# Layer 0's attention reordered: band own, index halo, band halo, index own

## The chip, the cores and the metric

The kernel runs on the 8 NeuronCores of one Trainium2 chip. Every core runs the same program on its own 128 frames of the prompt and recomputes what it needs of the frames before them; no core talks to another. The metric is device time in microseconds, of the slowest core. Engines are named as in the profile: PE (matrix products), DVE (vector), ACT (activation), POOL (GpSimd), SP (issues the loads).

## The reference, cut to what matters

Two layers of a streaming encoder. Layer 0 mixes two kinds of attention and concatenates their heads; layer 1 has a third kind; each layer ends with a SwiGLU block. Only layer 0's attention is touched by the change.

```python
# layer 0, A: sparse attention. An indexer scores all admissible keys,
score = einsum('btns,btn->bts', relu(einsum('btnd,bsd->btns', iq, ik)), iw)
sel_score, sel = top_k(where(admissible, score, -inf), topk)   # topk = 256
# softmax attention of 8 query heads on the selected keys (gathered k, v)
# layer 0, B: band attention. Each 64-frame chunk attends to itself and the 8
# chunks before it, with a learned bias per head and relative distance:
logits = q @ k.T * HEAD_DIM ** -0.5 + rel_bias[clip(k_pos - q_pos)]
p = softmax(where(valid, logits, -inf));  out = p @ v
mix = concatenate([out_a, out_b]) @ w_out_even
```

## The kernel before, in words

Each core holds eight slots of 128 frames: its own tile (slot 7), the halo tile in front of it (slot 6), and the older slots that serve as keys. In layer 0 it computes the attention of two query tiles, own (t = 0) and halo (t = 1), for both kinds. That makes four jobs: `B 0` (band own), `B 1` (band halo), `A 1` (index halo), `A 0` (index own). A job has four steps of two heads each, so the attention of layer 0 has 16 steps. `PLANS` holds the order of the jobs; `plan.first[j]` is the first step of the j-th job in that order.

All five engines run through the steps in the same order, each with its own list of work, written out by hand; semaphores join them. In step n:

- PE makes the logits of step n into two PSUM banks (line 746; head h waits until DVE has read the same bank of step n - 1), then the products with the values of step n - 2 (line 791), then the transposes of the probabilities of step n - 1 (line 774).
- DVE adds the mask and takes the row maximum (`mask_logits`, line 1631) into a buffer in `L`. For a band job the added tile is one that POOL has made of mask and bias; for an index job it is the mask that the search has left in `score`. `L` has four places of 640 columns in a band job and three of 1024 in an index job; `wait_logits_free` keeps a place until the head that used it has been transposed. After that, DVE does some operations of the search.
- ACT copies the transposes of step n - 1 into `PT` (line 1082), does the exponentials of step n (line 1066), some operations of its own search, and in steps 8 to 11 rounds one chunk of the output projection's weights to `w_hi` (line 401).
- POOL adds bias and mask for the two heads of a band step (lines 1259 and 1260, called `biased`), and in steps 8 to 11 makes the remainder `w_lo` of the chunk that ACT has just rounded (line 406, four pieces of 512 columns). In one step the bias stands ahead of the weights.

The search finds, for each query row, the 256th largest score bit by bit. `SEARCH` is one list of 145 small DVE operations: 114 for the halo tile (`HALO_ITEMS`), then 31 that finish the own tile. A bit is three operations: count, reached, bound. Six operations close a search: above, left, equal, scan, choose, mask. The own tile's upper bits and its first lower bits are searched by ACT (`OWN_SEARCH`, 26 items; a count item is three activations). The operations are dealt out by tables: `ITEMS_AFTER` and `OWN_AFTER` say how many follow each unit of the input projection, `ITEMS_PER_STEP` and `OWN_PER_STEP` how many follow each attention step. The item `merge 0` of DVE's list joins the two: it waits for ACT's `distance` item, and ACT's first lower count waits for it. Where an index job begins, DVE does whatever is left of that tile's search before the job's first logits.

Layer 0's input projection is a loop over 26 units of 24 matrix products; PE turns the result of unit u - 2 (line 640) after unit u, once DVE has finished it.

The kernel's lines that the change touches, and what calls them:

Of the kernel before, what the change touches and what calls it, by code (L numbers as in the profile page):

```python
# [24 lines left out]
P = 128  # L25
# [103 lines left out]
SEARCH += bits_of(1, True, range(15, -1, -1)) + [("floor", 1, None), ("distance", 1, None), ("merge", 1, None)]  # L129
SEARCH += bits_of(1, False, range(15, 8, -1)) + [("merge", 0, None)] + bits_of(1, False, range(8, -1, -1)) + finals_of(1)  # L130
OWN_MERGED = 1 + SEARCH.index(("merge", 0, None))
HALO_ITEMS = len(SEARCH)
SEARCH += [("take_over", 0, None)] + bits_of(0, False, range(OWN_LATE - 1, -1, -1)) + finals_of(0)
ITEMS_AFTER = {12: 4, 13: 4, 14: 6, 15: 3, **{u: 10 for u in range(16, 22)}, 22: 3, 23: 3, 24: 3}
ITEMS_PER_STEP = 5

OWN_SEARCH = [("count", True, b) for b in range(15, -1, -1)] + [("floor", None, None), ("distance", None, None)]
OWN_SEARCH += [("count", False, b) for b in range(15, OWN_LATE - 1, -1)]
OWN_AFTER = {13: 1, 14: 1, 15: 1, **{u: 2 for u in range(16, 22)}, 22: 3}
OWN_PER_STEP = 1  # L140
OWN_DISTANCE = 3 * 16 + 3
# [45 lines left out]

PLANS = [Plan([Job("B", 0), Job("B", 1), Job("A", 1), Job("A", 0)], 1, 2), Plan([Job("C", 0), Job("C", 1)], 2, 3)]


def build(nc, a):
    ctx = ExitStack()
    with ctx:
# [71 lines left out]
        L = z("L", [P, 3 * 1024], 38)  # L265
        added = [z(f"added{i}", [P, 640], kb) for i, kb in enumerate((102, 76, 58, 55, 104.5))]
        PT = z("PT", [P, 2048], 50)
        inv, y = z("inv", [P, 8, HD], 58), z("y", [P, 512], 60)
        c_mask = z("c_mask", [P, 2, 256], 62)
        flags_, mask_cum = z("flags", [P, 1024], 12, BF16), z("mask_cum", [P, 1024], 108)  # L270
        own_flags, own_signs = z("own_flags", [P, 1024], 112, mybir.dt.uint8), z("own_signs", [P, 512], 112, I32)
        halo_signs = z("halo_signs", [P, 512], 12, I32)

# [76 lines left out]
        def logits_of(job, n, h):  # L350
# [5 lines left out]
            return L[:, c:c + job.width]  # L356

        def added_of(m):

            return added[m] if m < 5 else added[(3, 4, 0)[m % 3]]  # L360

        def wait_logits_free(eng, plan, n, h):

            job, s = plan.jobs[plan.steps[n][0]], asem[0]
            m, b_heads = 2 * n + h, 2 * plan.first[2]
            before = m - 4 if job.kind == "B" else max(m - 3, b_heads - 1)
            if before >= 0:
                eng.wait_ge(s.pt_mm, plan.probs_moved(before // 2, before % 2))
# [188 lines left out]
        def _(sp):  # L557
# [38 lines left out]
            for i in range(OUT[0], UP[0]):  # L596
                load_chunk(sp, i)
            b_steps = PLANS[0].first[2]
            sp.wait_ge(asem[0].qk_mm, 2 * b_steps)
            sp.dma_start(x[:], a["x_own"]).then_inc(x_in, 16)  # L600
# [16 lines left out]
        def _(pe):  # L617
# [101 lines left out]
            def attention(layer):  # L719
# [3 lines left out]
                def logits(n):  # L723
# [9 lines left out]
                    if n == (4 if layer else plan.first[2]):  # L733
                        pe.wait_ge(tr_out, count_units(turned, layer, len(UNITS[layer]) - 1))
# [90 lines left out]
            def out_project(layer, n):  # L825
# [3 lines left out]
                heads_made = heads_kept if layer else s.o_lo  # L829
                pe.wait_ge(heads_made, (2, n_groups - 1)[layer])  # L830

# [74 lines left out]
        def _(act):  # L906
# [135 lines left out]
            def attention(layer):  # L1042
# [52 lines left out]
                for n in range(n_steps + plan.tail):  # L1095
# [11 lines left out]
                    if layer == 0:  # L1107
                        own_items(OWN_PER_STEP if n < plan.first[2] - 1 else len(OWN_SEARCH))
                    if out_chunk_at(layer, n) is not None:
# [59 lines left out]
        def _(pool):  # L1169
# [69 lines left out]
            def biased(plan):  # L1239

                def add_bias(n):
# [5 lines left out]
                    for h in range(2):  # L1247
                        m, head, far = 2 * n + h, 2 * i + h, 640 - NB + 1
                        if m == 1:
                            pool.wait_ge(piece_mm, len(PIECES))  # L1250
                        elif m in (2, 3):
                            pool.wait_ge(unit_mm, len(UNITS[0]))
                        elif m == 4:
                            pool.wait_ge(tr_mm, count_units(turned, 0, len(UNITS[0]) - LATE))
                        elif m >= 5:
                            pool.wait_ge(s.logit, m - 4 if m == 5 else m - 2)
                        buf = added_of(m)
# [57 lines left out]
        def _(dve):  # L1315
# [28 lines left out]
            def topk_item(k):  # L1344
# [8 lines left out]
                if k:  # L1353
                    dve.wait_ge(topk_step, k)
                sc, flags, cum, b_ = score[:, t, 0:w], flags_[:, 0:w], mask_cum[:, 0:w], bound[:, ts]
                if what in ("sign", "key"):
# [224 lines left out]
            def attention(layer):  # L1581
# [25 lines left out]
                def mask_logits(n):  # L1607
# [14 lines left out]
                    for h in range(2):  # L1622
# [3 lines left out]
                        if job.kind == "B":  # L1626
                            dve.wait_ge(s.add, m + 1)
                            add = added_of(m)[:, :]
                        else:
                            add = score[:, job.t, 0:w]  # L1630
# [302 lines left out]
```

## Time and profile before

| | |
|---|---|
| Median of 2 runs | 807.13 us (806.58 to 807.67) |
| The profiled execution | 810.77 us, span of its slowest core (core 0) 809.0 us |
| Spans of the other cores | 798.1 to 801.0 us |
| Mean granted clock of TensorE | 0.908 on core 0, 0.911 to 0.922 on the others |
| Busy, core 0 | PE 720.7 us (89%), DVE 512.6 (63%), POOL 494.6 (61%), ACT 414.9 (51%) |
| Layer 0's attention, core 0 | from 200.7 us (first masked logits) to 313.3 us (first product of the output projection) |

The page of the profile shows one execution on its slowest core. A row of a timeline is the start in us, the duration in us, engine, line, operation, output and inputs, the number of instructions that were merged into the row, and in brackets the engine's idle time before it and what ended that. Line 1631 is the masked logits of one head, so two such rows make a step.

### The profile page before, as it was taken

To read this page: it belongs to the slowest core of one execution; us is meant where nothing else is said; L and a number is where in the kernel's file an instruction comes from. 1 tells how busy PE (TensorE), PEld (TensorE's weight loads), DVE (VectorE), ACT (ScalarE), POOL (GpSimd) and SP (SyncE) were. 2 spreads that over 40 slices of the span, in tenths; PEclk is the share of its full clock that TensorE was granted. 3 is DMA by queue.
4 is the path that set the end of the run, shared out by engine and by line. 5 is a ranking of instruction groups with operands and counts; after the bars stand their busy time and mean duration, and the time that the engine had idled before them with its cause. 6 is when DMAs were issued, how large, how long until landed. Compare 5 with 4: busy or idle time off the path is not lost.

```text
span 809.0 us, 12117 instructions; the slowest of 8 cores (798.1 to 809.0 us)
## 1 busy us (share of the span) xinstructions
PE 720.7 (89%) x4402; PEld 613.4 (76%) x4402; DVE 512.6 (63%) x1032; ACT 414.9 (51%) x688; POOL 494.6 (61%) x508
## 2 busy tenths in 40 slices
PE   1996999999889599899999999997866769999998
PEld 1995646887656367688888888886644669999998
DVE  2764487998876942865556544445763386999742
ACT  5732456773789554643443334442367255655442
POOL 2578512546853700677777777768342357999884
PEclk9998999999889889988888888888967589999999
DMA  7934700026002100544445335465121125876672
GB/s 221 294 121 152 272 1 1 27 80 239 1 26 71 62 2 23 210 183 178 157 160 189 122 130 179 156 211 172 49 99 60 53 105 194 271 251 208 200 248 70
DMA packets 21627, 110.09 MB, mean 136 GB/s; under 512 B 2880, under 2 KB 5184, under 8 KB 12480
## 3 DMA queue, kind: packets, MB, share of 16 engines
q1 hardware_dynamic: 19552, 107.68, 39.3%
q10 hardware_dynamic: 2016, 1.64, 0.6%
q8 instruction: 35, 0.57, 0.3%
q14 instruction: 24, 0.20, 0.1%
HBM read 107.02 MB, written 2.29 MB: 135 GB/s over the span
## 4 chain that ended last, share of the span: by engine, by line
PE 73%; DVE 7%; ACT 7%; issue 3%; POOL 2%; DVEq 0%; POOLq 0%; ACTq 0%
PE bank L822 14%; PE s_banks L822 13%; PE bank L823 6%; PE s_banks L823 6%; PE s_banks L671 4%; PE s_banks L673 4%; PE s_banks L672 4%; PE s_banks L746 4%; PE bank L791 3%; ACT w_hi L401 3%; PE bank L774 3%; PE bank L650 2%; PE s_banks L821 2%; ACT PT L1082 1%; PE bank L821 1%
## 5 line engine op out<-in xcount | busy, mean ns | idle before, releaser
L406 POOL TENSOR_TENSOR w_lo<-raw,w_hi 128x320 fp32r<-128x320 f32 (+5 forms) x328 | 347.5, 1088 | 173.9 <-ACT w_hi L401 172.0
L401 ACT ACTIVATE w_hi<-raw 128x2048 fp32r<-128x2048 f32 (+3 forms) x102 | 175.3, 1719 | 171.7 <-PE s_banks L821 71.4
L822 PE MATMUL s_banks<-xg_hl,w_hi 128*128 128x512 f32 (+1 forms) x420 | 140.5, 389 | 10.8 <-DVE x L1666 10.8
L406 DVE TENSOR_TENSOR w_lo<-raw,w_hi 128x768 fp32r<-128x768 f32 (+5 forms) x92 | 111.6, 1213 | 60.8 <-ACT w_hi L401 60.8
L823 PE MATMUL s_banks<-xg_hl,w_lo 128*128 128x256 f32 (+1 forms) x420 | 112.9, 269 | 0.0
L822 PE MATMUL bank<-h_hl,w_hi 128*128 128x512 f32 (+1 forms) x336 | 108.6, 385 | 0.0
L822 PEld LDWEIGHTS s_banks<-xg_hl,w_hi 128*128 128x128 f32 x420 | 85.0, 202 | 19.5 <-issue 11.3
L671 PE MATMUL s_banks<-w_hi,act_hi 128*128 128x512 f32 (+1 forms) x192 | 76.3, 397 | 22.8 <-POOL w_lo L406 22.1
L823 PE MATMUL bank<-h_hl,w_lo 128*128 128x256 f32 (+1 forms) x336 | 89.3, 266 | 0.0
L823 PEld LDWEIGHTS s_banks<-xg_hl,w_lo 128*128 128x128 f32 x420 | 85.9, 204 | 1.2
L672 PE MATMUL s_banks<-w_hi,act_lo 128*128 128x512 f32 (+1 forms) x192 | 72.7, 379 | 0.0
L673 PE MATMUL s_banks<-w_lo,act_hi 128*128 128x512 f32 (+1 forms) x192 | 72.7, 379 | 0.0
L822 PEld LDWEIGHTS bank<-h_hl,w_hi 128*128 128x128 f32 x336 | 66.8, 199 | 7.1
L823 PEld LDWEIGHTS bank<-h_hl,w_lo 128*128 128x128 f32 x336 | 67.7, 201 | 0.4
L671 PEld LDWEIGHTS s_banks<-w_hi,act_hi 128*128 128x128 f32 x192 | 38.5, 201 | 38.3 <-issue 28.4
L822 PE MATMUL bank<-xg_hl,w_hi 128*128 128x512 f32 (+1 forms) x196 | 64.5, 385 | 0.0
L823 PE MATMUL bank<-xg_hl,w_lo 128*128 128x256 f32 (+1 forms) x196 | 52.1, 266 | 0.0
L1365 DVE TENSOR_SCALAR_CACHE_REDUCE flags<-score,ranking 128x896 bf16<-128x896 int16 (+2 forms) x40 | 46.9, 1172 | 1.3
L1210 POOL TENSOR_SCALAR head_rstd<-head_ss,tok_eps 128x8 f32<-128x8 f32 (+2 forms) x24 | 8.1, 339 | 64.3 <-DVE head_ss L1402 63.6
L1300 POOL TENSOR_TENSOR h_hl<-f_h,h_hl 128x256 fp32r<-128x256 f32 (+1 forms) x44 | 45.8, 1043 | 0.0
L1082 ACT ACTIVATE PT<-bank 128x512 f32<-128x512 f32 (+1 forms) x72 | 34.1, 541 | 21.0 <-PE bank L774 20.9
L673 PEld LDWEIGHTS s_banks<-w_lo,act_hi 128*128 128x128 f32 x192 | 38.2, 199 | 5.5
(207 smaller groups left out, 1492.1 us busy)
## 6 DMA issues: line engine op xcount, KB each, us to landing
raw<-in_w SPq DMA_DIRECT2D x66, 1024.0 KB, 5.8
raw<-in_w SPq DMA_DIRECT2D x32, 704.0 KB, 4.4
x_stage<-in_x_slots SPq DMA_DIRECT2D x8, 512.0 KB, 7.2
raw<-in_w SPq DMA_DIRECT2D x2, 656.0 KB, 11.9
consts<-in_consts SPq DMA_DIRECT2D x1, 1033.5 KB, 14.8
bias<-in_bias SPq DMA_DIRECT2D x1, 1028.0 KB, 7.3
score<-in_a_mask SPq DMA_DIRECT2D x1, 1024.0 KB, 5.0
kT_b<-in_cache_b_kT SPq DMA_DIRECT2D x1, 1024.0 KB, 9.9
```

Of the source, the lines that this page charges most:

```text
L401: act.activation(w_hi[i % RING][:, 0:w], raw[i % RING][:, 0:w], ACT.Copy).then_inc(hi_made, 1)
L406: return eng.tensor_tensor(w_lo[i % RING][:, c0:c1], raw[i % RING][:, c0:c1], w_hi[i % RING][:, c0:c1].bitcast(F32), ALU.subtract)
L671: pe.matmul(out, x_hi(k), hi, start=(k == 0), stop=False)
L672: pe.matmul(out, x_lo(k), hi, start=False, stop=False)
L673: mm = pe.matmul(out, x_hi(k), lo, start=False, stop=(k == KT - 1))
L746: mm = pe.matmul(dst[:, c:c + w], query(job, pair, r), keys(job, pair, r, c // P, w), start=True, stop=True)
L774: mm = pe.transpose(pt_bank(no)[:, P * m:P * m + q], src[0:q, :], ident[0:q, 0:q])
L822: pe.matmul(out[:, 0:2 * n], hi, x_hl[:, :, 0:n], start=first, stop=False)
L823: return pe.matmul(out[:, 0:n], lo, x_hl[:, 0, 0:n], start=False, stop=False)
L1082: act.activation(dst, src, ACT.Copy).then_inc(s.pt_out, 1)
L1300: pool.tensor_tensor(h_hl[:, u, 1, 0:n], f_h[:, u % 2, 0:n], h_hl[:, u, 0, 0:n].bitcast(F32), ALU.subtract).then_inc(h_lo_made, 1)
L1365: ins = dve.tensor_scalar(flags, src, b_, None, ALU.is_ge, ALU.add, accum_out=at_least[:, ts])
```

## The change

The jobs stand in the order B 0, A 1, B 1, A 0. What follows from it in the code:

- The halo search ends before step 4 (before: step 8), the own search before step 12 as it did. DVE does 7 search operations after each of steps 0 to 3 and 4 after each of steps 4 to 11 (`STEP_ITEMS`); before, 5 after each of steps 0 to 11, with 0 after some and the rest ahead of step 12. `merge 0` stands one bit earlier in the list.
- ACT does three items instead of two after units 16, 18 and 20, and two instead of one per attention step. Those after unit 22 are then three lower counts, where a count, floor and distance stood.
- The bias for the band halo is added in steps 8 to 11. It uses two new buffers (`added5` in the first half of `band_mask`'s place, `added6` in that of the halo's flags) and the buffer in `PT`'s upper end; new waits go with them. The own tile's flags move to a place of their own.
- `wait_logits_free` now drains `L` at every change of job: the first heads of a job wait until the last head of the job before it has been transposed.
- SP's load of `x` waits for the logits of step 11 (before: step 7), since the band halo's keys lie in its place. Behind it on SP's queue stand the first two chunks of the SwiGLU block.
- `out_chunk_at` is not touched: its steps are still 8 to 11.

```diff
-SEARCH += bits_of(1, False, range(15, 8, -1)) + [("merge", 0, None)] + bits_of(1, False, range(8, -1, -1)) + finals_of(1)
+SEARCH += bits_of(1, False, range(15, 9, -1)) + [("merge", 0, None)] + bits_of(1, False, range(9, -1, -1)) + finals_of(1)
-ITEMS_PER_STEP = 5
+STEP_ITEMS = [7, 4, 4, 0]
-OWN_AFTER = {13: 1, 14: 1, 15: 1, **{u: 2 for u in range(16, 22)}, 22: 3}
-OWN_PER_STEP = 1
+OWN_AFTER = {13: 1, 14: 1, 15: 1, **{u: 3 - u % 2 for u in range(16, 22)}, 22: 3}
+OWN_PER_STEP = 2
-PLANS = [Plan([Job("B", 0), Job("B", 1), Job("A", 1), Job("A", 0)], 1, 2), Plan([Job("C", 0), Job("C", 1)], 2, 3)]
+PLANS = [Plan([Job("B", 0), Job("A", 1), Job("B", 1), Job("A", 0)], 1, 2), Plan([Job("C", 0), Job("C", 1)], 2, 3)]
-        added = [z(f"added{i}", [P, 640], kb) for i, kb in enumerate((102, 76, 58, 55, 104.5))]
+        added = [z(f"added{i}", [P, 640], kb) for i, kb in enumerate((102, 76, 58, 55, 104.5, 33, 12))]
+        ADDED = (0, 1, 2, 3, 4, 0, 3, 4, 5, 6, 5, 6, 3, 5, 6, 3)
         def wait_logits_free(eng, plan, n, h):
-            m, b_heads = 2 * n + h, 2 * plan.first[2]
-            before = m - 4 if job.kind == "B" else max(m - 3, b_heads - 1)
+            before = max(m - (4 if plan.jobs[j].kind == "B" else 3), 2 * plan.first[j] - 1)
...
-            sp.wait_ge(asem[0].qk_mm, 2 * b_steps)
+            sp.wait_ge(asem[0].qk_mm, 2 * PLANS[0].first[3])
...
                     if layer == 0:
-                        own_items(OWN_PER_STEP if n < plan.first[2] - 1 else len(OWN_SEARCH))
+                        own_items(OWN_PER_STEP if n < plan.first[1] - 1 else len(OWN_SEARCH))
...
                         elif m >= 5:
-                            pool.wait_ge(s.logit, m - 4 if m == 5 else m - 2)
+                            last_use = max([x for x in range(m) if ADDED[x] == ADDED[m]], default=7)
+                            if m == 9:
+                                pool.wait_ge(topk_step, HALO_ITEMS)
+                            pool.wait_ge(s.logit, last_use + 1 + (8 if last_use >= 8 else 0))
+                        if ADDED[m] == 3 and m >= 8:
+                            pool.wait_ge(s.pv_mm, plan.first[2])
...
-                        for j, done in ((2, HALO_ITEMS), (3, len(SEARCH))):
+                        for j, done in ((1, HALO_ITEMS), (3, len(SEARCH))):
...
-                        topk_items(min(ITEMS_PER_STEP, HALO_ITEMS - items[0]) if n < plan.first[2] else ITEMS_PER_STEP)
+                        topk_items(min(STEP_ITEMS[plan.steps[n][0]], (HALO_ITEMS if n < plan.first[1] else len(SEARCH)) - items[0]))
```

How the instructions stand, at two places. First POOL's list in the attention, from the last bias of band halo to the third weight chunk, before (`added` are the bias tiles, `w_lo` the weights' remainders, `o_hl` the finished heads):

```order
L1259 TENSOR_SCALAR added0_113<-band_mask_111,bias_110 128x384
L1260 TENSOR_TENSOR added0_113<-band_mask_111,bias_110 128x256
L1259 TENSOR_SCALAR added3_116<-band_mask_111,bias_110 128x384
L1260 TENSOR_TENSOR added3_116<-band_mask_111,bias_110 128x256
L406 TENSOR_TENSOR w_lo0_79<-raw0_71,w_hi0_75 128x512 x4
L406 TENSOR_TENSOR w_lo1_80<-raw1_72,w_hi1_76 128x512 x4
L1272 TENSOR_TENSOR o_hl1_128<-y_120,o_hl1_128 128x4x128
L406 TENSOR_TENSOR w_lo2_81<-raw2_73,w_hi2_77 128x512 x4
```

In the change the same engine has, from the bias of step 8 to that of step 10:

```order
L1270 TENSOR_SCALAR added5_118<-band_mask_111,bias_110 128x384
L1271 TENSOR_TENSOR added5_118<-band_mask_111,bias_110 128x256
L1270 TENSOR_SCALAR added6_119<-band_mask_111,bias_110 128x384
L1271 TENSOR_TENSOR added6_119<-band_mask_111,bias_110 128x256
L413 TENSOR_TENSOR w_lo0_79<-raw0_71,w_hi0_75 128x512 x4
L1270 TENSOR_SCALAR added5_118<-band_mask_111,bias_110 128x384
L1271 TENSOR_TENSOR added5_118<-band_mask_111,bias_110 128x256
L1270 TENSOR_SCALAR added6_119<-band_mask_111,bias_110 128x384
L1271 TENSOR_TENSOR added6_119<-band_mask_111,bias_110 128x256
L413 TENSOR_TENSOR w_lo1_80<-raw1_72,w_hi1_76 128x512 x4
L1270 TENSOR_SCALAR added3_116<-band_mask_111,bias_110 128x384
L1271 TENSOR_TENSOR added3_116<-band_mask_111,bias_110 128x256
```

Before, all band bias stood ahead of all four chunks; now the bias of steps 9, 10 and 11 stands behind the chunk of the step before it.

Second, ACT's list from unit 22 to unit 23 of the projection, in the change (`own_flags` begins a count item, `p_sq` are the squares of a unit, of which DVE makes the norm):

```order
L956 ACTIVATE p_sq_95<-s_banks0 128x512
L938 DMA out_bv<-v_b_103 128x512
L997 ACTIVATE own_flags_126,ranking_70<-score_100,ranking_70 128x1024
L1000 ACTIVATE ranking_70<-ranking_70 128x1
L1002 ACTIVATE ranking_70<-ranking_70 128x1
L997 ACTIVATE own_flags_126,ranking_70<-score_100,ranking_70 128x1024
L1000 ACTIVATE ranking_70<-ranking_70 128x1
L1002 ACTIVATE ranking_70<-ranking_70 128x1
L997 ACTIVATE own_flags_126,ranking_70<-score_100,ranking_70 128x1024
L1000 ACTIVATE ranking_70<-ranking_70 128x1
L1002 ACTIVATE ranking_70<-ranking_70 128x1
L956 ACTIVATE p_sq_95<-s_banks1 128x512
```

Before, one count, floor and distance stood between the two `p_sq`; now three counts do, the first of which waits for `merge 0` on DVE.

## Rows read from the trace of the kernel before

**Rows 1.** Waits from 200 to 315 us: waiter, ender, total, times, longest.
```profile
PE s_banks L746 <- DVE neg_max L1631: 15.3, 5, 9.7
```

**Rows 2.** Windows: stretch, length; PE, PEld, DVE, ACT, POOL busy; clock; DMA; GB/s.
```profile
273.40:283.40 10.00, 0.30 (x2) 0.06 (x1) 9.72 (x12) 1.00 (x3) 4.46 (x4) 0.73 0.00 0
```

**Rows 3.** Timeline of PE, 190 to 314 us.
```profile
191.95 0.60 PE L640 MATMUL s_banks<-consts,p_out 128*128 128x128 f32 x4
...
217.92 1.31 PE L791 MATMUL bank<-PT,v_b 128*64 128x128 f32 x20
...
239.81 2.40 PE L791 MATMUL bank<-PT,v_b 128*64 128x128 f32 x20
...
283.43 4.92 PE L746 MATMUL s_banks<-kT_a,qT_a 64*128 64x512 f32 x8 [9.73 <-DVE neg_max L1631]
...
313.29 0.50 PE L822 MATMUL s_banks<-o_hl,w_hi 128*128 128x512 f32 x1
```

**Rows 4.** Timeline of DVE: where the jobs' masked logits begin and end.
```profile
200.66 0.82 DVE L1631 CUSTOM_DVE_ANT_0 L<-s_banks,added 128x640 f32<-128x640 f32 x1 [1.09 <-PE s_banks L746]
...
222.52 0.82 DVE L1631 CUSTOM_DVE_ANT_0 L<-s_banks,added 128x640 f32<-128x640 f32 x1
...
248.64 1.09 DVE L1631 CUSTOM_DVE_ANT_0 L<-s_banks,score 128x896 f32<-128x896 f32 x1 [7.88 <-PE bank L774]
...
267.11 1.09 DVE L1631 CUSTOM_DVE_ANT_0 L<-s_banks,score 128x896 f32<-128x896 f32 x1 [0.40 <-PE bank L774]
...
282.15 1.22 DVE L1631 CUSTOM_DVE_ANT_0 L<-s_banks,score 128x1024 f32<-128x1024 f32 x1
```

**Rows 5.** Timeline of DVE: operations of the search.
```profile
185.32 1.14 DVE L1365 TENSOR_SCALAR_CACHE_REDUCE flags<-score,ranking 128x896 bf16<-128x896 f32 x1
...
188.28 1.23 DVE L1378 SCALAR_TENSOR_TENSOR score<-score 128x1024 f32<-128x1024 bf16 x1
...
205.25 1.15 DVE L1365 TENSOR_SCALAR_CACHE_REDUCE flags<-score,ranking 128x896 bf16<-128x896 f32 x1
...
206.93 1.15 DVE L1365 TENSOR_SCALAR_CACHE_REDUCE flags<-score,ranking 128x896 bf16<-128x896 f32 x1
...
226.81 1.05 DVE L1386 TENSOR_SCALAR flags<-score,ranking 128x896 bf16<-128x896 f32 x1
...
231.03 2.02 DVE L1388 TENSOR_TENSOR_SCAN mask_cum<-flags 128x896 f32<-128x896 bf16 x1
...
234.26 1.58 DVE L1392 TENSOR_SCALAR score<-mask_cum,ranking 128x896 f32<-128x896 f32 x1
...
281.36 0.75 DVE L1392 TENSOR_SCALAR score<-mask_cum,ranking 128x1024 f32<-128x1024 f32 x1
```

**Rows 6.** Timeline of ACT, 164 to 254 us.
```profile
164.01 1.15 ACT L991 ACTIVATE own_flags<-score,ranking 128x1024 uint8<-128x1024 int16 x1
...
165.94 1.15 ACT L991 ACTIVATE own_flags<-score,ranking 128x1024 uint8<-128x1024 int16 x1
...
186.18 0.60 ACT L950 ACTIVATE p_sq<-s_banks 128x512 f32<-128x512 f32 x1 [1.77 <-PE s_banks L673]
...
217.92 0.83 ACT L1066 ACTIVATE L<-L,neg_max 128x640 f32<-128x640 f32 x1
218.64 0.20 ACT L1066 ACTIVATION_READ_ACCUMULATOR L<-L,neg_max 128x1 f32 x1
...
251.90 1.90 ACT L401 ACTIVATE w_hi<-raw 128x2048 fp32r<-128x2048 f32 x1
```

**Rows 7.** Timeline of POOL, 225 to 259 us.
```profile
225.53 1.24 POOL L1259 TENSOR_SCALAR added<-band_mask,bias 128x384 f32<-128x384 f32 x1
226.74 0.64 POOL L1260 TENSOR_TENSOR added<-band_mask,bias 128x256 f32<-128x256 f32 x1
...
235.34 1.61 POOL L1259 TENSOR_SCALAR added<-band_mask,bias 128x384 f32<-128x384 f32 x1
...
253.87 4.99 POOL L406 TENSOR_TENSOR w_lo<-raw,w_hi 128x512 fp32r<-128x512 f32 x4 [14.30 <-ACT w_hi L401]
```

More of the change, by code:

```diff
@@ L271, in build @@
         own_flags, own_signs = z("own_flags", [P, 1024], 112, mybir.dt.uint8), z("own_signs", [P, 512], 112, I32)
+        late_flags = z("late_flags", [P, 1024], 112, BF16)
         halo_signs = z("halo_signs", [P, 512], 12, I32)
@@ L356, in logits_of, with band_head @@
             return L[:, c:c + job.width]
+        def band_head(plan, n, h):
+            return 2 * (plan.steps[n][1] + plan.jobs[0].steps * plan.jobs[plan.steps[n][0]].t) + h
+        ADDED = (0, 1, 2, 3, 4, 0, 3, 4, 5, 6, 5, 6, 3, 5, 6, 3)
         def added_of(m):
-            return added[m] if m < 5 else added[(3, 4, 0)[m % 3]]
+            return added[ADDED[m]]
         def wait_logits_free(eng, plan, n, h):
-            job, s = plan.jobs[plan.steps[n][0]], asem[0]
-            m, b_heads = 2 * n + h, 2 * plan.first[2]
-            before = m - 4 if job.kind == "B" else max(m - 3, b_heads - 1)
+            j = plan.steps[n][0]
+            m, s = 2 * n + h, asem[0]
+            before = max(m - (4 if plan.jobs[j].kind == "B" else 3), 2 * plan.first[j] - 1)
             if before >= 0:
@@ L597, in _ @@
                 load_chunk(sp, i)
-            b_steps = PLANS[0].first[2]
-            sp.wait_ge(asem[0].qk_mm, 2 * b_steps)
+            sp.wait_ge(asem[0].qk_mm, 2 * PLANS[0].first[3])
             sp.dma_start(x[:], a["x_own"]).then_inc(x_in, 16)
@@ L732, in logits @@
                         pe.wait_ge(ccache_in, 48)
-                    if n == (4 if layer else plan.first[2]):
+                    if n == (4 if layer else plan.first[1]):
                         pe.wait_ge(tr_out, count_units(turned, layer, len(UNITS[layer]) - 1))
@@ L829, in out_project @@
                 heads_made = heads_kept if layer else s.o_lo
-                pe.wait_ge(heads_made, (2, n_groups - 1)[layer])
+                pe.wait_ge(heads_made, n_groups - 1)
                 def part(m, half):
@@ L1247, in add_bias @@
                     for h in range(2):
-                        m, head, far = 2 * n + h, 2 * i + h, 640 - NB + 1
+                        m, head, far = band_head(plan, n, h), 2 * i + h, 640 - NB + 1
                         if m == 1:
@@ L1354, in topk_item @@
                     dve.wait_ge(topk_step, k)
-                sc, flags, cum, b_ = score[:, t, 0:w], flags_[:, 0:w], mask_cum[:, 0:w], bound[:, ts]
+                sc, flags, cum, b_ = score[:, t, 0:w], (late_flags, flags_)[t][:, 0:w], mask_cum[:, 0:w], bound[:, ts]
                 if what in ("sign", "key"):
@@ L1626, in mask_logits @@
                         if job.kind == "B":
-                            dve.wait_ge(s.add, m + 1)
-                            add = added_of(m)[:, :]
+                            dve.wait_ge(s.add, band_head(plan, n, h) + 1)
+                            add = added_of(band_head(plan, n, h))[:, :]
                         else:
```

## The prediction

> **What bounds the kernel now.** I read the waits of layer 0's attention first, then the windows, then each engine's timeline. One wait stands out: PE waits for DVE's row maxima 15.3 us in all, 9.7 of them at once [rows 1]. That is the stop ahead of step 12: PE does 0.30 us in 10 us while DVE is busy for 9.72 [rows 2]. What DVE does there is the rest of the own search: index halo's last masked logits end at 268.1 (267.11 plus some 1.0), index own's first start at 282.15 [rows 4], and PE goes on at 283.43 at its lower clock [rows 3]. So the attention has four stretches, by the first masked logits of each job [rows 4] and the first product of the output projection [rows 3]:
>
> - band own, 200.66 to 222.52: 21.9 us
> - band halo, 222.52 to 248.64: 26.1 us, whose last 7.9 are a drain: DVE waits until PE has transposed the last band head
> - index halo, 248.64 to 282.15: 33.5 us, of which 19.5 are steps and 14.0 are search
> - index own and the tail, 282.15 to 313.29: 31.1 us
>
> Nothing else runs beside this stage that could hide it, so a microsecond here is one at the end. I price the stretches of the new order one by one.
>
> **Before the attention: +4.1 us.** ACT's three items after unit 22 are now lower counts, and the first waits for `merge 0`. DVE reaches that where the count of 185.32 stood [rows 5], because its backlog is the same; the merge takes 1.23 [rows 5] and is done at 186.55. Three count items at 1.93 (164.01 to 165.94) end at 192.35. Only then do the squares of unit 23 follow, which stood at 186.18 [rows 6]. DVE needs them before it may finish unit 22 (sums, then finish, in its list), and PE turns unit 22 in order after unit 24, at 191.95 [rows 3]. Squares 0.60 [rows 6], then DVE's two operations, which I put at 0.7 each as 640 columns take 0.82 [rows 4]: PE waits until 194.4, so 2.45 us. After such a wait PE's products take about twice as long (2.40 against 1.31 for the same twenty [rows 3]); how long that lasts is unknown here. Bounds: nothing, or all of the last unit (24 products, about 5.5 us from 191.95 on, doubled). I take 1.6, nearer to nothing, since 2.45 us of idling are far fewer than the 9.73 ahead of 283.43, where one group of logits was slow [rows 3]. Together +4.1, bounds 2.4 and 8. The three items that ACT does more after units 16 to 20 (5.8 us) fall into the stretch where it runs ahead of PE; nothing.
>
> **Band own: +5.8 us.** Seven search operations a step instead of five make DVE the bound. Its work from the first masked logits to index halo's: eight heads at 0.75 (two start 0.75 apart), 6.0; the finish of the last unit and the first bound, from 202.2 to 205.25, 3.1 [rows 4, 5]; seven bits at 1.68 (205.25 to 206.93), 11.8; and the closing six: count and left 1.4, equal 1.05, scan and choose 3.2 (231.03 to 234.26), mask 0.75 to 1.58, together 6.4 to 7.3 [rows 5]. Sum 27.7 against 21.9. ACT has two items a step here in place of one, 3.9 us beside the rest of its step, and stays inside DVE's seven. Bounds +5 and +8. The drain ahead of index halo is hidden: PE's transposes of step 3 end while DVE still scans.
>
> The mask is where a page speaks. It took 1.58 while POOL ran bias at 1.61 instead of 1.24, and 0.75 alone, although wider [rows 5, 7]. The Trainium skill, "GPSIMD Engine Reference", section "Key points", says that GpSimd shares its SBUF interfaces with VectorE and contends with instructions in a two-port mode or with two SBUF inputs. The trace agrees in these rows; if every bias of steps 9 to 11 met such an instruction, the sum would be 2 us higher. I don't add it: the searches beside POOL there are counts, which read one input, but for the last few.
>
> **Index halo: -9.6 us.** Its four steps keep their 19.5 us [rows 4]. The 14.0 us of search behind them go, since the own search is dealt out to steps 4 to 11 and 145 operations end there. In their place comes a drain, as the next job's buffers are laid out differently: bounds 2.6 (two groups of twenty at 1.31 [rows 3]) and 7.9 [rows 4]. I take 4.4: PE finishes 28 products and 28 transposes, 1.8 each by 28/20 of 1.31, and 0.7 of logits. 23.9 against 33.5.
>
> **Band halo: +21.5 us.** Here lies the cost. POOL's list now has the bias of step n+1 behind the weights of step n by the order shown for it; those wait for ACT's rounding, that stands behind step n's exponentials, which wait for step n's masked logits, which wait for the bias of step n. That is a closed ring, once around per step:
>
> - exponentials of the second head after its logits, 0.83 and 0.20: 1.0 [rows 6]
> - rounding to `w_hi` 1.90, POOL starts 0.07 after it ends: 2.0 [rows 6, 7]
> - `w_lo`, four pieces: 5.0 [rows 7]
> - bias of two heads, 1.24 and 0.64 each: 3.8 [rows 7]
> - the second head's masked logits: 0.9 [rows 4]
>
> 12.7 us a step. Before, POOL had both, but one after the other: bias in steps 0 to 7, weights in 8 to 11, and a 14.30 us pause between them [rows 7]. The bias of step 8 is still free: its two buffers are new, and POOL does it long before. So step 8 takes 1.6, then three rounds 38.1, 0.6 more for a finished group that ACT must copy in one of them, then a drain: half of 4.92, 2.40, and as much for the transposes, 7.3 [rows 3]; warm it would be half of that. PE idles most of each round, so I take 7.3. 47.6 against 26.1.
>
> **Index own and the tail: 0.** Same steps, same start at the low clock. SP's load of `x` and the two chunks behind it are issued in step 11 instead of step 7; the output projection's end, where they are needed, is over 31 us off (the tail stretch alone), so they land under it. Without that cover they would cost their landing time. The early half of the output projection waits for three groups of heads instead of two; the third is band halo's, done two steps into index own.
>
> **Sum.** 4.1 + 5.8 - 9.6 + 21.5 = +21.8 us. The profiled execution took 810.77, which is 3.64 above the median of 807.13; it would become 832.6, and the median 828.9. I forecast **829 us**, 2.7% slower. (A measurement of this kernel tells about 2% from no change: below 791 is faster, above 823.3 slower.)
>
> **Rivals.**
>
> - *The ring does not close.* If POOL has the bias of steps 9 to 11 done ahead of the weights, band halo costs its old 26.1 us: 4.1 + 5.8 - 9.6 = +0.3, **807**, no change. For it: POOL pauses long enough before step 8 [rows 7]. Against: the order of its list, and only two buffers of bias are free by then. It decides at one point: whether the bias of step 9 starts before the first chunk's `w_lo`. Chance 7%.
> - *Only POOL paces.* If ACT's rounding ran ahead of the logits, a round would be 5.0 + 3.8 = 8.8 us [rows 7], 3.9 less three times: **817**, within 2%. Against: ACT's list. Chance 10%.
> - *Longer still.* POOL beside two-input work at 1.61 for 1.24 [rows 7], PE slow through index halo as well (its logits at 4.92 [rows 3] instead of about half, four steps): 2 + 4 x 2 = 10 more, **839**. Chance 13%.
> - *The stop only moves.* DVE's 14 us of search do go into steps 4 to 11, but the steps have drains in them already, so less is won than was taken out; this is in the sum, as 4.4 and 7.3.
>
> **Chances and range.** Forecast 70%, and of it most above 823.3, since all its bounds must sink together to fall below. Slower 0.78, no change 0.19, faster 0.03. The range, 8 in 10: the low ends (2.4, 5, drains of 2.6 and 3.7) sum to +14, 821, and the range goes on to the second rival but not to the first; above, it reaches the third: **817 to 839**.
>
> **What would show it.** In the new profile: PE has no wait near 10 us for search ahead of index own; DVE's masked logits in band halo wait for POOL's bias, three times 8 us or more; POOL's four `w_lo` groups of 5.0 us stand 12 to 13 us apart with bias between them; that stretch is 45 to 50 us long, band own 27 to 29. PE waits 2 to 3 us for DVE's `p_out` near 192. I am wrong if the bias of steps 9 to 11 is not what DVE waits for, or if index halo's stretch does not shrink by 8 us or more.

## The result, and the profile after

| | before | after |
|---|---|---|
| Median | 809.17 us (10 runs) | 834.85 us (11 runs) |
| Ratio, with its 95% interval | | 1.0312 [1.0292, 1.0331] |
| The profiled execution | 810.77 us, span 809.0 | 834.73 us, span 832.9 (core 0 in both) |

The change makes the kernel 3.1% slower, some 26 us. Here and below a ratio compares only executions in which neither die was slowed; bias_own and bias_own_lay have four and three of these among twelve. In the new kernel `mask_logits` is line 1642 (before 1631), the logits' products L752, the products with the values L797, the transposes L780, POOL's bias L1270 and L1271, `w_hi` L408 and `w_lo` L413.

The waits of the attention come first again: waiter, line and ender, total, times, longest, 200 to 338 us of core 0 (two rows ahead of these are left out).

```profile
PEld s_banks L752 <- DVE neg_max L1642: 25.9, 12, 6.2
DVE L L1642 <- POOL added L1271: 24.6, 6, 7.7
POOL w_lo L413 <- ACT w_hi L408: 24.2, 4, 13.3
DVE L L1642 <- PE bank L780: 23.1, 7, 5.5
PE s_banks L752 <- DVE neg_max L1642: 22.9, 9, 6.0
```

Where before one stop of 9.7 us stood out [rows 1], the engines now wait for one another: DVE six times for POOL's bias, POOL four times for ACT's rounding (the longest, 13.3 us, stands ahead of the first chunk). PE still waits for DVE: 14.8 of the 22.9 us for logits that wait for bias, and 3.1 for the search that closes ahead of index halo.

The windows of the four stretches of core 0, the new kernel's first: stretch, length; busy time of PE, PEld, DVE, ACT, POOL with their instructions; granted clock; DMA share; GB/s.

```profile
202.53:229.78 27.25, 20.54 (x140) 14.63 (x140) 25.65 (x58) 21.70 (x50) 13.29 (x14) 0.87 0.00 1
229.78:258.34 28.56, 27.28 (x196) 19.71 (x196) 18.01 (x40) 16.33 (x33) 4.93 (x5) 0.82 0.00 1
258.34:306.26 47.92, 32.11 (x164) 20.93 (x164) 19.97 (x38) 21.04 (x35) 32.57 (x29) 0.68 0.17 67
306.26:338.63 32.37, 29.49 (x245) 21.09 (x246) 11.55 (x22) 19.63 (x37) 1.98 (x2) 0.89 0.00 1
```

Band own is DVE's (25.65 of 27.25 busy). In index halo PE is busy 27.28 of 28.56, at a clock of 0.82. In band halo no engine is busy for more than 32.57 of 47.92: that is what a ring of waits looks like, since no engine is the bound. The clock of 0.68 there is its consequence: with the ring gone it is 1.00 in the same stretch (both_bias below, core 3, 261.23 to 283.76).

One round of the ring, in the timelines of ACT, POOL and DVE (start, duration, engine, line, operation, output and inputs, and in brackets the idle time before it with its ender; here and below, rows between those shown are left out):

```profile
272.68 0.83 ACT L1072 ACTIVATE L<-L,neg_max 128x640 f32<-128x640 f32 x1 [0.99 <-DVE neg_max L1642]
274.02 1.89 ACT L408 ACTIVATE w_hi<-raw 128x2048 fp32r<-128x2048 f32 x1
276.00 4.93 POOL L413 TENSOR_TENSOR w_lo<-raw,w_hi 128x512 fp32r<-128x512 f32 x4 [4.36 <-ACT w_hi L408]
280.90 1.25 POOL L1270 TENSOR_SCALAR added<-band_mask,bias 128x384 f32<-128x384 f32 x1
282.92 0.82 DVE L1642 CUSTOM_DVE_ANT_0 L<-s_banks,added 128x640 f32<-128x640 f32 x1 [7.74 <-POOL added L1271]
284.75 0.82 DVE L1642 CUSTOM_DVE_ANT_0 L<-s_banks,added 128x640 f32<-128x640 f32 x1 [0.99 <-POOL added L1271]
```

The second head's logits of steps 8 to 11 start at 259.09, 271.81, 284.75 and 297.35, so three rounds of 12.7, 12.9 and 12.6 us. The exit from 297.35 to 306.26 takes 8.9.

### The profile page after: what moved, and what is told of

It is laid out like the page before. It is cut to its first block, busy times and chain, and to the rows that moved or that the text cites. A ratio compares the mean times of both kernels' runs of the same rounds, so it can differ in the third digit from the quotient of the medians.

```text
span 832.9 us, 12120 instructions; the slowest of 8 cores (822.7 to 832.9 us)
## 1 busy us (share of the span) xinstructions
PE 736.0 (88%) x4402; PEld 621.3 (75%) x4402; DVE 513.2 (62%) x1032; ACT 416.7 (50%) x688; POOL 493.5 (59%) x508
## 3 DMA queue, kind: packets, MB, share of 16 engines
HBM read 107.02 MB, written 2.29 MB: 131 GB/s over the span
## 4 chain that ended last, share of the span: by engine, by line
PE 64%; DVE 12%; POOL 6%; ACT 6%; issue 4%; DVEq 0%; ACTq 0%; POOLq 0%
PE bank L828 13%; PE s_banks L828 13%; PE bank L829 6%; PE s_banks L829 6%; DVE flags L1376 4%; PE s_banks L752 4%; PE bank L797 3%; POOL w_lo L413 3%; ACT w_hi L408 3%; PE bank L780 3%; PE s_banks L677 2%; PE bank L656 2%; PE s_banks L679 2%; PE s_banks L678 2%; PE s_banks L827 2%
## 5 line engine op out<-in xcount | busy, mean ns | idle before, releaser
L413 POOL TENSOR_TENSOR w_lo<-raw,w_hi 128x320 fp32r<-128x320 f32 (+5 forms) x328 | 347.3, 1087 | 180.2 <-ACT w_hi L408 179.2
L408 ACT ACTIVATE w_hi<-raw 128x2048 fp32r<-128x2048 f32 (+3 forms) x102 | 175.1, 1717 | 165.1 <-PE s_banks L827 70.4
L413 DVE TENSOR_TENSOR w_lo<-raw,w_hi 128x768 fp32r<-128x768 f32 (+5 forms) x92 | 113.2, 1231 | 58.9 <-ACT w_hi L408 58.9
L1283 POOL TENSOR_TENSOR o_hl<-y,o_hl 128x512 fp32r<-128x512 f32 (+1 forms) x8 | 9.4, 1180 | 64.8 <-ACT o_hl L1099 64.8
L828 PEld LDWEIGHTS bank<-xg_hl,w_hi 128*128 128x128 f32 x196 | 38.8, 198 | 3.8
```

What stands on the lines that cost most here:

```text
L408: act.activation(w_hi[i % RING][:, 0:w], raw[i % RING][:, 0:w], ACT.Copy).then_inc(hi_made, 1)
L413: return eng.tensor_tensor(w_lo[i % RING][:, c0:c1], raw[i % RING][:, c0:c1], w_hi[i % RING][:, c0:c1].bitcast(F32), ALU.subtract)
L828: pe.matmul(out[:, 0:2 * n], hi, x_hl[:, :, 0:n], start=first, stop=False)
```

## Where the time went, by stretches

The stretches are cut as in the prediction, but the tail ends with DVE's last sum for the heads, 0.2 us behind the first product of the output projection. "Mean" is the mean over the eight cores of the profiled execution, each core's stretches cut by the same rows of its own trace.

| | forecast | core 0 | mean of the cores, before and after |
|---|---|---|---|
| start of the attention | +4.1 | +1.9 | +3.3 (198.5, 201.8) |
| band own | +5.8 | +5.4 | +5.4 (21.4, 26.8) |
| index halo | -9.6 | -5.0 | -5.9 (33.5, 27.6) |
| band halo | +21.5 | +21.8 | +22.8 (24.9, 47.7) |
| index own and tail | 0 | +1.0 | -0.4 (31.1, 30.7) |
| all that follows | 0 | -1.2 | +0.4 (491.7, 492.1) |
| sum | +21.8 | +23.9 | +25.6 |

In the experiments below, what follows the attention is the same work, and took 479 to 492 us with the granted clock of the core and execution (means of 0.95 and of 0.91 to 0.93); so I compare stretches, which repeat within 1 to 3 us, and take from the total time only its interval.

## Experiments

My theory: the ring of band halo costs all that the change loses; it is closed by two orders, ACT's (rounding behind the exponentials) and POOL's (bias behind the weights); the rest is DVE-bound band own, a later start, and index halo, which gives back less than forecast. The rivals: POOL alone paces band halo; the drains at each change of job cost the time; the stop ahead of index own needed the new order of jobs to go.

Means of the stretches, us (labels as below). The runs come from three chips; each ratio is to the kernel before on the same chip, and `again` is the kernel after, unchanged, on the chip of both_bias, front10 and old_dealt:

| | start | band own | index halo | band halo | index own, tail | ratio to before |
|---|---|---|---|---|---|---|
| again | 202.9 | 26.5 | 27.2 | 47.6 | 29.9 | 1.030 [1.025, 1.036] |
| act_early | 203.8 | 26.5 | 27.1 | 33.3 | 32.3 | 1.024 [1.013, 1.034] |
| both_early | 203.6 | 26.5 | 32.9 | 25.0 | 29.1 | 1.013 [1.006, 1.020] |
| both_bias | 203.7 | 26.7 | 27.0 | 22.5 | 30.7 | 0.999 [0.996, 1.002] |
| own_deal | 197.3 | 26.8 | 28.0 | 47.8 | 30.3 | 1.033 [1.023, 1.044] |
| layout | 203.5 | 27.6 | 25.4 | 47.7 | 30.8 | 1.034 [1.026, 1.041] |
| front10 | 203.7 | 33.4 | 24.6 | 48.5 | 29.5 | 1.042 [1.041, 1.044] |
| bias_own | 196.9 | 26.9 | 28.2 | 22.5 | 29.1 | 0.995 [0.991, 1.000] |
| bias_own_lay | 201.1 | 27.9 | 25.2 | 29.0 | 29.1 | 1.003 [1.000, 1.006] |
| old_dealt (old order: band halo, then index halo) | 196.3 | 21.1 | 27.8 | 27.1 | 31.6 | 0.996 [0.993, 1.000] |
| old_tuned (old order) | 196.3 | 21.1 | 24.4 | 28.1 | 32.4 | 0.994 [0.992, 0.995] |

In bias_own_lay two cores start at 214.2 and 212.8, the six others at 195.1 to 198.4; in old_tuned one core's tail of 37.3 raises the mean from 31.7.

**The yardstick (after_again).**

> The kernel after, unchanged, on the same chip as the three others, as the yardstick for stage lengths: ratio 1.029 to 1.033; band own 27, index halo 28.5, band halo 48, all within 1 us.

The means of the four stretches repeat within 1 us. Index halo, 27.2, is 1.3 below what I had written, which was the length on core 0.

**ACT's half of the ring (act_early).** ACT rounds the chunks in steps 4 to 7; POOL's list stays.

```diff
+        def round_chunk_at(layer, n):
+            return out_chunk_at(layer, n if layer else n + PLANS[0].first[1])
...
-                    if out_chunk_at(layer, n) is not None:
-                        split_hi(act, out_chunk_at(layer, n))
+                    if round_chunk_at(layer, n) is not None:
+                        split_hi(act, round_chunk_at(layer, n))
```

> The change with one move: ACT rounds the four weight chunks in steps 4 to 7 (index halo) instead of 8 to 11; POOL's list is untouched. Ring theory: the ring loses ACT's limb (exponentials 1.0 and rounding 2.0 no longer stand between logits and weights), and POOL alone paces band halo at 5.0 + 3.8 = 8.8 us a step instead of 12.7: three times 3.9 = 11.7 us less there, 0 to 3 us more in index halo, so 823 to 827 us. Rival, POOL's bias waits for its buffers (two heads back) and the weights are beside the point: no change, 835. Rival, PE's low clock in that stretch sets the pace: no change, 835.

Band halo falls from 47.6 to 33.3: the ring is open, and ACT's order was half of it. Both rivals on record, a wait for bias buffers and PE's low clock as the pace, would have left it as it was. POOL now paces: its groups of `w_lo` start 9.8 and 9.2 us apart, of which 8.8 are its own work. That is the rival "only POOL paces", which fits this list of ACT's and not that of the change. Something else came up on DVE, in core 3's timelines (here `late_flags` at L1401 is the own search's `equal`, L1403 its `scan`):

```profile
265.19 4.99 POOL L413 TENSOR_TENSOR w_lo<-raw,w_hi 128x512 fp32r<-128x512 f32 x4
275.02 4.93 POOL L413 TENSOR_TENSOR w_lo<-raw,w_hi 128x512 fp32r<-128x512 f32 x4
276.57 3.93 DVE L1401 TENSOR_SCALAR late_flags<-score,ranking 128x1024 bf16<-128x1024 f32 x1
284.18 4.92 POOL L413 TENSOR_TENSOR w_lo<-raw,w_hi 128x512 fp32r<-128x512 f32 x4
285.14 6.12 DVE L1403 TENSOR_TENSOR_SCAN mask_cum<-late_flags 128x1024 f32<-128x1024 bf16 x1
```

`equal` took 3.93 us and `scan` 6.12, where the same two took 0.75 and 2.29 in the kernel after. POOL's trains of four pieces end at 279.95 and 289.10; `equal` ends 0.55 us behind the one, `scan` 2.16, about its own length, behind the other. So here they seem to have waited for the rest of the train. That is no rule: inside the train of eight pieces in old_dealt below, the two took 1.16 and 3.24. The 3.8 us that `scan` lost stand ahead of index own. The Trainium skill, "SBUF — State Buffer", section "Who interferes with whom", says that VectorE and GpSimd hold a shared pair of ports as an exclusive lock, for a whole instruction. By that the longest wait would be one piece, 1.24 us in this trace; the trace agrees that DVE is held up, but it was held up for 3.2 and 3.8 us, some three pieces.

**Both halves (both_early).** Rounding and remainder both in steps 4 to 7.

```diff
 def out_chunk_at(layer, n):
-            k = n - PLANS[0].first[2]
+            k = n - PLANS[0].first[1]
```

> The change with the four weight chunks moved as a whole, rounding on ACT and remainders on POOL, to steps 4 to 7. Ring theory: no ring is left, band halo falls from 47.9 us to its old 26 or below, index halo grows by 0 to 3: 811 to 816 us. Rival, the bias in steps 8 to 11 is itself too slow with two buffers: a step cannot be under 2 x 1.9 plus the logits, and band halo stays above 30: 818 or more.

Band halo is down to 25.0, its old length. But index halo grew by 6, by one new wait (core 6):

```profile
265.32 0.82 DVE L1642 CUSTOM_DVE_ANT_0 L<-s_banks,added 128x640 f32<-128x640 f32 x1 [9.21 <-POOL added L1271]
267.15 0.82 DVE L1642 CUSTOM_DVE_ANT_0 L<-s_banks,added 128x640 f32<-128x640 f32 x1 [0.99 <-POOL added L1271]
```

The bias of step 8, which had been free, stood behind all four chunks now. It was 9.2 us late.

**Its place on POOL's list (both_bias).** As both_early, with the bias of step 8 ahead of the weights.

```diff
-                    if 0 < n < n_steps and plan.jobs[plan.steps[n][0]].kind == "B":
+                    if layer == 0 and n == plan.first[1]:
+                        biased(plan)(plan.first[2])
+                    elif 0 < n < n_steps and plan.jobs[plan.steps[n][0]].kind == "B" and n != plan.first[2]:
                         biased(plan)(n)
```

> Weights rounded and split in steps 4 to 7, and the bias of step 8 put ahead of the weights on POOL. Theory (the loss in band halo is the order on POOL's and ACT's lists, nothing else): no masked logits of band halo wait for POOL for more than 1.5 us; band halo near its old 26 us, index halo 25 to 29; the 9.2 us wait of the run before is replaced by a drain of some 3, so the time is 5 to 7 us under that run: ratio 1.004 to 1.008. Rival (POOL has too little time in steps 4 to 11, or DVE is slowed beside it, so the wait moves once more): ratio stays at 1.012 or above, with a new wait for POOL or for DVE.

In core 3, where steps 8 and 9 start (the logits are L1644 here and in the two kernels made from it):

```profile
261.23 0.82 DVE L1644 CUSTOM_DVE_ANT_0 L<-s_banks,added 128x640 f32<-128x640 f32 x1 [3.39 <-PE bank L780]
267.36 0.82 DVE L1644 CUSTOM_DVE_ANT_0 L<-s_banks,added 128x640 f32<-128x640 f32 x1 [0.20 <-POOL added L1271]
269.27 0.82 DVE L1644 CUSTOM_DVE_ANT_0 L<-s_banks,added 128x640 f32<-128x640 f32 x1 [1.08 <-POOL added L1271]
```

On no core is a wait for POOL in band halo over 1.1 us, band halo takes 22.5, and the ratio is 0.999, below what I had written. With two lists in another order, and the jobs in the new one, the time is that of the kernel before: the theory of the ring holds.

**The start (own_deal).** ACT's items after the units as before the change.

```diff
-OWN_AFTER = {13: 1, 14: 1, 15: 1, **{u: 3 - u % 2 for u in range(16, 22)}, 22: 3}
+OWN_AFTER = {13: 1, 14: 1, 15: 1, **{u: 2 for u in range(16, 22)}, 22: 3}
```

> The change with ACT's items after the projection's units as before (2 after each of units 16 to 21, then count, floor, distance after unit 22); per attention step still two. Theory: ACT no longer waits for the merge ahead of the squares of unit 23, PE's wait of 2.15 us for DVE goes, and the attention starts 1.9 us earlier: 833 us. Rival: the three items that move back into the attention lengthen band own on ACT and the gain is given back: 835.

The start moves from some 203.5 to 197.3, by 6 us and not by the 1.9 that I had taken from core 0. In the kernel after, the rows in question were (ACT, DVE, PE, core 0):

```profile
186.11 1.15 ACT L997 ACTIVATE own_flags<-score,ranking 128x1024 uint8<-128x1024 f32 x1 [6.34 <-DVE score L1389]
192.39 0.69 DVE L1413 TENSOR_REDUCE head_ss<-p_sq 128x8 f32<-128x512 f32 x1 [4.87 <-ACT p_sq L956]
193.73 0.66 PE L646 MATMUL s_banks<-consts,p_out 128*128 128x128 f32 x4 [2.15 <-DVE p_out L1456]
```

PE's wait at L646 is absent in own_deal: the three lower counts are the cause of the stop. What PE does behind it differs by core. The windows of the next unit in the kernel after, first on core 0, then on core 1 (columns as above):

```profile
193.73:199.70 5.97, 5.97 (x28) 4.96 (x29) 5.34 (x12) 1.50 (x3) 5.56 (x8) 1.00 0.15 58
190.05:197.62 7.57, 7.57 (x28) 6.12 (x29) 6.90 (x15) 1.50 (x3) 7.16 (x10) 0.77 0.01 2
```

Cores 3, 4, 5 and 7 are like core 1: the clock fell, and the unit took 1.6 us longer. In `again` the wait is 4.2 us on every core and the unit takes 7.6 to 8.7 us; together that is the 6 us. The ratio, 1.033, does not show them; its interval reaches from 1.023 to 1.044 and can't.

**The drains (layout).** One layout of 1024 columns for all jobs, so that no job waits until the job before has been emptied.

```diff
-                c = 640 * ((2 * n + h) % 4) if job.kind == "B" else 1024 * ((2 * n + h) % 3)
+                c = 1024 * ((2 * n + h) % 3)
...
-            before = max(m - (4 if plan.jobs[j].kind == "B" else 3), 2 * plan.first[j] - 1)
+            before = m - 3
```

> The change with one layout of the logits buffer for both kinds of job in layer 0 (three places of 1024 columns, none of 640), so that no job waits until the job before it has been transposed. If the drains cost what DVE waits in them (5.3 in index halo's second head, 3.0 and 2.9 at the two exits), 6 to 11 us go: 824 to 829. If PE works through most of a drain, only PE's idle time there goes, 1.0 and 1.5 us and something for the clock: 831 to 834.

The first two heads of band halo, in core 1's DVE:

```profile
259.02 0.82 DVE L1642 CUSTOM_DVE_ANT_0 L<-s_banks,added 128x640 f32<-128x640 f32 x1
261.37 0.82 DVE L1642 CUSTOM_DVE_ANT_0 L<-s_banks,added 128x640 f32<-128x640 f32 x1 [1.52 <-issue]
```

The drain of 3 us at the first head is gone, half of it comes back at the second, and 1 us in band own, where three places of L serve instead of four. Index halo is 1.7 us shorter, the four stretches together are 0.4 longer than in `again`: the drains are not what bounds.

**What ate index halo's gain (front10).** DVE's items dealt so that the halo search closes a step before it is needed.

```diff
-STEP_ITEMS = [7, 4, 4, 0]
+STEP_ITEMS = [10, 4, 4, 0]
```

> The kernel after, but DVE's search items after each of steps 0 to 3 are dealt 10, 10, 8, 0 in place of 7 each, so that the closing of the halo search stands a step ahead of its use. Theory (index halo fell short because PE stopped 3.1 us for the closing search and then ran at the low clock): no PE wait over 1 us ahead of step 4, the wait of the second step's masked logits (5.3 us) sinks to 2 to 3, index halo 24 to 25 us, band own 27 to 28; ratio 1.026 to 1.029. Rival (PE is slow in index halo because of the drain or of the whole band own stage, where DVE bounds): index halo stays at 28 to 29 and the ratio at 1.031. Second rival: more search ahead of steps 1 and 2 only moves the stop there; band own 29 to 30, index halo 24 to 25, ratio 1.031.

First PE in the kernel after, from the halo's first logits on, then DVE's second step:

```profile
230.93 4.36 PE L752 MATMUL s_banks<-kT_a,qT_a 64*128 64x512 f32 x8 [3.13 <-DVE neg_max L1642]
236.27 2.40 PE L797 MATMUL bank<-PT,v_b 128*64 128x128 f32 x20
238.60 2.65 PE L780 MATMUL bank<-consts,L 128*128 128x128 f32 x14
240.72 1.09 DVE L1642 CUSTOM_DVE_ANT_0 L<-s_banks,score 128x896 f32<-128x896 f32 x1 [5.29 <-PE bank L780]
245.25 1.85 PE L780 MATMUL bank<-consts,L 128*128 128x128 f32 x14
247.03 2.38 PE L752 MATMUL s_banks<-kT_a,qT_a 64*128 64x512 f32 x8
```

and the same place in front10 (core 3):

```profile
236.73 2.78 PE L752 MATMUL s_banks<-kT_a,qT_a 64*128 64x512 f32 x8 [1.33 <-DVE neg_max L1642]
240.03 1.31 PE L797 MATMUL bank<-PT,v_b 128*64 128x128 f32 x20
241.27 1.85 PE L780 MATMUL bank<-consts,L 128*128 128x128 f32 x14
242.51 1.09 DVE L1642 CUSTOM_DVE_ANT_0 L<-s_banks,score 128x896 f32<-128x896 f32 x1 [1.36 <-PE bank L780]
```

The windows of the kernel after around the stop (columns as above):

```profile
220.00:230.93 10.93, 7.27 (x68) 5.39 (x65) 10.54 (x22) 6.63 (x17) 0.00 (x0) 0.97 0.01 2
230.93:241.18 10.25, 10.25 (x47) 6.94 (x47) 4.82 (x12) 3.91 (x8) 0.00 (x0) 0.53 0.00 0
241.18:252.75 11.57, 11.57 (x102) 8.50 (x101) 9.60 (x21) 8.27 (x19) 4.93 (x5) 1.00 0.01 1
```

PE stops 3.13 us, as on every core, because DVE closes the search. The granted clock, 0.97 ahead of that, is 0.53 in the 10 us behind it, near the lower of the two levels, 1.2 GHz, and back at 1.00 then: 4.36, 2.40 and 2.65 where the same groups take 2.38, 1.31 and 1.85. DVE's second head waits 5.29 for those transposes. On core 3 the same stop is followed by one slow group only, the logits at 4.11, and index halo takes 25.9 there against 28.6. In front10, without the long stop, it waits 1.36, and index halo takes 24.6 on each of the eight cores, as forecast with 23.9. So the theory of the term holds. As a cure it fails: band own took 33.4, 7 more than in the kernel after, and more than the second rival gave it. The search is still DVE's work and stands ahead of steps 1 to 3 now; PE's stop stands there too (3.51 us, with a granted clock of 0.55 in the 5.8 us behind it), and the drain ahead of index halo, which the closing search had covered, shows (DVE waits 6.68 for PE there).

**Start and ring together (bias_own).** both_bias with own_deal's line.

> New order of jobs, weights in steps 4 to 7 behind the bias of step 8, and ACT's search items dealt after the units as in the kernel before. Theory (the later start is ACT's three lower counts ahead of the squares of unit 23): first masked logits 5 to 7 us earlier than in the run before with the weights alone moved, the four stretches as there (26.7, 26 to 28, 22.5, 29 to 32); ratio 0.990 to 0.994. Rival (the start is set by something else, or ACT's items that are left over lengthen band own): start within 2 us of that run or band own 29 and more; ratio 0.998 to 1.001.

Start 196.9, the stretches as in both_bias; ratio 0.995 [0.991, 1.000] against an expected 0.990 to 0.994. The 6 us are in the trace; in the time, the interval overlaps that of both_bias.

**And one layout (bias_own_lay).**

> As bias_own, with one layout of L for all jobs, so that no head waits until the last head of the job before is transposed. Theory (PE is the bound once POOL and DVE are out of the way, and goes on through the drain): each head still waits for a transpose, only another; index halo 25 to 26, band halo 22 to 23, ratio within 0.003 of bias_own. Rival (the drains themselves cost, 3 us a job): ratio 0.005 to 0.010 below bias_own.

Both theories missed: band halo grew from 22.5 to 29.0. Index halo is 3 us shorter, but POOL's chunks (10.12 us for the last two) are not, so the bias of step 9 comes 2.67 us late (core 0):

```profile
259.25 0.82 DVE L1644 CUSTOM_DVE_ANT_0 L<-s_banks,added 128x640 f32<-128x640 f32 x1 [2.67 <-POOL added L1271]
268.91 0.82 DVE L1644 CUSTOM_DVE_ANT_0 L<-s_banks,added 128x640 f32<-128x640 f32 x1 [3.60 <-issue]
```

The 3.60 of the second row, one step on, follows from the first in good part: PE had stopped 2.35 us for the late logits, its granted clock was 0.52 from 262.05 to 269.00, and the products and transposes ahead of this head took 2.40 and 2.24 where 1.31 each is usual, 2.0 us more. The rest I can't put down to one cause.

**The stop without the new order (old_dealt, old_tuned).** The kernel before, in its own order of jobs, with the search dealt so that the own tile's part runs on in steps 5 to 11.

```diff
-OWN_PER_STEP = 1
+OWN_PER_STEP = 2
...
-                        topk_items(min(ITEMS_PER_STEP, HALO_ITEMS - items[0]) if n < plan.first[2] else ITEMS_PER_STEP)
+                        topk_items(min(ITEMS_PER_STEP, len(SEARCH) - items[0]))
```

> The kernel before, in its old order of jobs; ACT does two search items per attention step in place of one, and DVE runs on into the own tile's search in steps 5 to 11 in place of pausing in steps 6 and 7. Theory (the stop ahead of index own was a matter of how the search is dealt, and needed no new order of jobs): the PE wait of 9.7 us ahead of step 12 goes, index halo falls from 33.5 to 20 to 24 us, band halo and band own stay within 1 us: 9 to 11 us less, ratio 0.986 to 0.990. Rival (the steps have no room for the items, or ACT's part comes too late): the search lengthens steps 5 to 11 by what it saves; ratio 0.996 to 1.000.

Index halo falls from 33.5 to 27.8, not to 20 to 24, and the ratio is the rival's. PE's longest wait for DVE is 4.0 us on core 0 in place of 9.7. The closing operations still stood ahead of index own, and beside POOL's eight pieces of `w_lo` (13.90 us there):

```profile
267.75 1.16 DVE L1386 TENSOR_SCALAR flags<-score,ranking 128x1024 bf16<-128x1024 f32 x1
268.94 3.24 DVE L1388 TENSOR_TENSOR_SCAN mask_cum<-flags 128x1024 f32<-128x1024 bf16 x1
272.21 2.12 DVE L1390 SCALAR_TENSOR_TENSOR mask_cum<-mask_cum,ranking,score 128x1024 f32<-128x1024 f32 x1
274.36 1.63 DVE L1392 TENSOR_SCALAR score<-mask_cum,ranking 128x1024 f32<-128x1024 f32 x1
```

8.15 us for four operations that take 6.0 in the kernel after, where `mask` alone met POOL, and 5.1 by their shortest rows (0.75, 2.29, 1.28, 0.75). In old_tuned, which also has old_dealt's two items a step on ACT, they stand in steps 9 and 10:

```diff
-ITEMS_PER_STEP = 5
+STEP_ITEMS = [5, 5, 5, 5, 6, 6, 6, 10, 7, 2, 2, 0]
...
+                        topk_items(STEP_ITEMS[n])
```

> The kernel before in its old order; ACT two search items per step, DVE's items dealt 5, 5, 5, 5, 6, 6, 6, 10, 7, 2, 2 after steps 0 to 10, so that the long closing operations of the own search (scan 3.24, choose 2.12, mask 1.63 us in the run dealt 5 each) stand in steps 9 and 10 and not ahead of index own. Theory: the stop ahead of index own is gone altogether, index halo 22 to 24 us against 27.8 there, the other stretches within 1.5 us; ratio 0.988 to 0.992. Rival (DVE bounds steps 4 to 10 now, or the closing operations slow beside POOL's weights lengthen those steps): index halo 25 to 28, ratio 0.994 to 0.998.

Index halo 24.4, ratio 0.994 [0.992, 0.995]: a little under 1% faster than the kernel before, and 3.6% faster than the change (0.994 to 1.030 or 1.031). PE has no wait for DVE ahead of index own any more. The time fell short of what I had written, by band halo's 28.1; that the ten search items in its last step are the reason is argued, not shown. So the stop ahead of index own needed no new order. Of all kernels here this one has the lowest ratio, though the intervals of bias_own and old_dealt overlap its own.

## Why the prediction was right, and where not

- **The ring: right.** 12.7 us a round was forecast, 12.6 to 12.9 came; 47.6 for the stretch, 47.9 came. act_early, both_early and both_bias open it piece by piece. POOL's groups of `w_lo` start 13.1, 12.4 and 12.6 apart. Of the three waits for bias the first is 7.4 (both heads), under the 8 I had named; the others are 8.7 and 8.5.
- **Band own: right.** 27.25 against 27.7. The halo's `mask` took 0.69, a little under the lower of its bounds; POOL was idle beside it. The 2 us that I had not added for the shared ports did not come: the bias of steps 9 to 11 took 1.24 or 1.25, not 1.61.
- **The start: right on five cores of eight.** PE's wait of 2.15 stands where forecast with 2.45, by the forecast chain; on the other cores it is 2.4 to 3.4. The 1.6 us for the low clock behind it came on cores 1, 3, 4, 5 and 7, whose next unit took 7.57 to 7.60 us at a granted clock of 0.77 or 0.78, and not on cores 0, 2 and 6, where it took 5.97 to 6.07 at 0.98 to 1.00. The 1.6 was a guess between bounds; that it fits so well is luck. On core 0, whose rows I had priced, the term was 1.9, over the cores 3.3, against 4.1.
- **Index halo: the mis-sized term.** I wrote "its four steps keep their 19.5 us" and -9.6 in all; it was -5.0 on core 0 and -5.9 over the cores, so "does not shrink by 8 us or more", one of the two signs against me, came true. I had DVE's closing search in band own's sum, but not the stop that it makes for PE, 3.13 us, and the low clock behind that. I had the price for it in hand [rows 3], but laid it only behind the stop at the start and in a rival with 13%.
- **The drains:** 4.4 forecast for index halo, some 5 came (253.35 to 258.34). 7.3 for band halo; from the end of the last logits, 8.1. My reason for taking the low clock there, that PE idles most of each round, was wrong: it was busy 32.11 of 47.92 us, at that clock.
- **Index own and the tail:** 0 forecast, between -0.4 and +1.0; no new wait for `x` or the third group of heads.

Two errors of opposite sign, 2.2 and 4.6 us on core 0, with smaller ones left the sum 2 us short of the trace; that they partly cancel is luck. Of the 6 us between 829 and 834.85, another 2 are the yardstick: the kernel before read 809.17 in ten runs, 807.13 in two.

## What to carry to other kernels

When a step is moved, read each engine's list as a loop: follow each wait from the moved step back to itself, and if the chain closes through several engines, the round costs the sum of all its pieces, though every engine is idle for about a third of it or more. Undoing it took changes of order alone, ACT's and then POOL's, and each of them showed the next wait until the last was made. Before a stop is taken away by changing the order of large pieces, ask whether the small work in it can be dealt out where it stands.

## What was not expected of the hardware

POOL's remainders hold up DVE more than [rows 5, 7] let one think: beside a train of four pieces `equal` took 3.9 to 4.0 us and `scan` 6.12 on all eight cores of act_early, alone 0.75 and 2.29, though the search's counts keep 1.28 beside POOL. The trace names one tensor that the scan reads, but the code passes `flags` for both of its inputs. Inside the train of eight in old_dealt the two took 1.16 and 3.24; what decides between the two cases is not shown.

And the length of a stop of PE does not tell what follows it. At the start of the attention in the kernel after, waits of 2.38 to 2.55 and of 3.38 us were followed by the low clock on five cores, and waits of 2.15, 2.63 and 3.33 were not on three, all behind the same dense products. The stop of 3.13 or 3.14 us in band own was followed by it on every core, for some 4 us on core 3 (0.58 from 230.63 to 234.67, then 1.00) and for 10 us on core 0, where three groups took 1.4 to 1.8 times as long. What decides it is not shown either.
